# Attention norms one block later, last FFN channel blocks tile by tile, projections ahead of the value products

**Trace summary.** One profiled execution on the slowest core, in us unless ns is written; L12 is line 12 of the kernel. 1 busy time (PEld: TensorE's weight loads), 2 busy tenths in 40 slices (PEclk: granted clock), 3 DMA queues, 4 the chain that ended last, 5 costly groups with the idle time before them and its releaser, 6 DMA issues.

```text
span 2507.5 us, 36765 instructions; the slowest of 8 cores (2499.6 to 2507.5 us)
## 1 busy us (share of the span) xinstructions
PE 2355.5 (94%) x13314; PEld 1129.4 (45%) x13314; DVE 1210.4 (48%) x2360; ACT 1022.6 (41%) x1693; POOL 139.9 (6%) x165
## 2 busy tenths in 40 slices
PE   8999999899999999999998788877789999999999
PEld 3444444344444444444443454544454444444444
DVE  5655554575454531124444455655555464433344
ACT  4211111366777782247312666766662231011110
POOL 0000000410000000000001111111100000000000
PEclk9999999999999999999999999999999999999999
DMA  8222222435142341340112001110023312021203
GB/s 221 51 38 38 41 49 40 125 72 82 30 85 49 66 74 39 67 85 10 25 34 51 8 10 19 36 25 10 10 43 103 101 26 51 18 51 34 51 18 135
DMA packets 86506, 132.85 MB, mean 53 GB/s; under 512 B 71616, under 2 KB 72000, under 8 KB 74816
## 3 DMA queue, kind: packets, MB, share of 16 engines
q0 software_dynamic: 10512, 75.50, 16.8%
q1 hardware_dynamic: 75824, 55.00, 8.3%
HBM read 172.43 MB, written 16.78 MB: 75 GB/s over the span
## 4 chain that ended last, share of the span: by engine, by line
PE 84%; DVE 7%; POOL 2%; issue 2%; ACT 2%; DMA 1%; SPq 0%; DVEq 0%; POOLq 0%; ACTq 0%
PE pw L645 24%; PE pw L623 11%; PE pw L1157 9%; PE pw L897 8%; PE pw L1134 6%; PE pw L895 4%; PE pw L1599 4%; PE pw L1536 4%; POOL nsq L1810 2%; PE pw L1368 2%; PE pw L1850 2%; PE pw L1532 2%; PE pw L1568 2%; DVE qraw L1695 1%; DMA RT<-rets 1%
## 5 line engine op out<-in xcount | busy, mean ns | idle before, releaser
L645 PE MATMUL pw<-hT,wbuf 128*128 128x512 bf16 x2816 | 653.4, 380 | 3.7 <-DVE hT L552 3.2
L645 PEld LDWEIGHTS pw<-hT,wbuf 128*128 128x128 bf16 x2816 | 275.7, 98 | 338.0 <-issue 7.8
L663 ACT ACTIVATE sgf<-pw 128x512 f32<-128x512 f32 x176 | 104.9, 597 | 730.2 <-PE pw L645 730.2
L623 PE MATMUL pw<-uu,wbuf 128*128 128x512 bf16 x1408 | 351.0, 382 | 9.1 <-DVE xT L748 9.1
L1665 ACT ACTIVATE ET<-pw 128x1024 bf16<-128x1024 f32 x224 | 220.3, 1021 | 76.1 <-PE pw L1568 76.0
L725 DVE TENSOR_TENSOR uu<-pw,sgf 128x512 bf16<-128x512 f32 x176 | 121.6, 692 | 242.8 <-PE pw L645 236.6
L897 PE MATMUL pw<-wbuf,hT 128*128 128x512 bf16 x1024 | 232.7, 381 | 4.0 <-DVE Tm L1010 4.0
L623 PEld LDWEIGHTS pw<-uu,wbuf 128*128 128x128 bf16 x1408 | 137.7, 98 | 178.8 <-issue 17.5
L1599 PE MATMUL pw<-Vd,ET 128*128 128x129 bf16 x2176 | 167.5, 224 | 11.5 <-DVE dU L1713 10.4
L748 DVE SCALAR_TENSOR_TENSOR xT<-pw,xT 128x512 f32<-128x512 f32 x192 | 130.3, 688 | 96.1 <-PE pw L623 93.3
L1134 PE MATMUL pw<-hT,wbuf 128*128 128x512 bf16 x704 | 166.3, 379 | 0.0
(11 more groups left out here) (169 smaller groups left out, 2767.2 us busy)
## 6 DMA issues: line engine op xcount, KB each, us to landing
wbuf<-w_in POOLq DMA_DIRECT2D x26, 1024.0 KB, 10.3
wbuf<-w_ffn_in POOLq DMA_DIRECT2D x21, 1024.0 KB, 9.8
wbuf<-w_ffn_out POOLq DMA_DIRECT2D x10, 1024.0 KB, 9.1
xT<-x SPq DMA_DIRECT2D x8, 1024.0 KB, 13.1
xs<-xT SPq DMA_DIRECT2D x4, 2048.0 KB, 8.2
wbuf<-w_br_ret POOLq DMA_DIRECT2D x4, 1024.0 KB, 8.9
wbuf<-w_mem_kv POOLq DMA_DIRECT2D x4, 1024.0 KB, 9.2
x2l<-xs SPq DMA_DIRECT2D x2, 2048.0 KB, 15.7
```

Source lines behind the costliest of these rows:

```text
L623: mm = pe.matmul(bk(bank), lhsT=wt[:, r * 1024 + c * 128:r * 1024 + (c + 1) * 128], rhs=uu[uu_slot(*u)][:, :], start=r == 0, stop=r == len ...
L645: mm = pe.matmul(bk(bank_), lhsT=wt[:, o:o + 128], rhs=hs(t, k), start=k == 0, stop=k == KC - 1)
L663: act.activation(out=sgf[g % 3][:, :], in_=bk(bank), func=AF.Silu)._wait_ge(*fin.at(tag, b, t, j, 0)).then_inc(*silu.up(tag, b, t, j))
```

**Old kernel.**

| what | value |
|---|---|
| time, median of 3 (range) | 2512.17 us (2511.57 to 2513.93) |
| profiled execution: its time; span of its slowest core | 2508.65 us; 2507.5 us |
| TensorE matmul busy | 2355.5 us (94%) |
| VectorE busy | 1210.4 us (48%) |
| ScalarE busy | 1022.6 us (41%) |
| GpSimd busy | 139.9 us (6%) |
| chain that ended last, by engine | PE 84%, DVE 7%, POOL 2%, issue 2%, ACT 2%, DMA 1% |

**Reference program.**

```python
def reference(x, mem, ...):                       # x (8, 2048, 1024)
    x = x + 0.5 * swiglu_ffn(rms_norm(x, g_ffn1), w_ffn1_in, w_ffn1_out)      # D_FF 2816
    h = rms_norm(x, g_mix)
    rq, rk, rv, rg, dq, dk, dv, mq, gates = split(h @ w_in)                   # 13312 columns
    ret = rms_norm(retention(rq, rk, rv, positions)) * silu(rg)               # 4 heads, chunks of 128
    dqn = rms_norm(dq.reshape(B, S, 8, 2, 64), g_diff_q)                      # 8 heads, 2 maps of 64
    dkn = rms_norm(dk.reshape(B, S, 8, 2, 64), g_diff_k)
    dif = diff_attention(dqn, dkn, dv, lam)       # causal: softmax(map 0) - lam * softmax(map 1), times v
    dif = rms_norm(dif, g_diff_out) * (1 - lam_init)
    mo  = memory_attention(...)                   # 256 memory tokens
    gt = sigmoid(gates)
    y = gt[0] * (ret @ w_br_ret) + gt[1] * (dif @ w_br_diff) + gt[2] * (mo @ w_br_mem)
    x = x + y @ w_o
    return x + 0.5 * swiglu_ffn(rms_norm(x, g_ffn2), w_ffn2_in, w_ffn2_out)
```

**Change tried.**

- The FFN's blocks 9 and 10 run tile by tile instead of block by block, so output units of the last pair start earlier. The square sums and norms for the mixers move with them: tiles 0 and 1 in FFN 1, tiles 2 and 3 in the first retention unit, and the scaled inputs of tiles 1, 2 and 3 in the first three units.
- In an attention block the half projections stand between the scores and the value products, and the norm matmul of a projection that ended in the block before stands behind all value products. ScalarE does Ln in that block and Exp in the next, VectorE scales in the block after that. VectorE's copy of a projection becomes the first thing of the next block (after a scaling that is due), which is still behind the tail pieces of the projection's own block.
- Filler is spread evenly over a head's 18 blocks, at most two halves in one; two projections move from the lead-in into head 0, and the gate units of head 7 are partly moved to heads 4 to 6. The lead-in uses four PSUM banks, not two.

```diff
 def ffn_cells(tag):
-    cells = [(b, t) for b in range(11) for t in range(NT)]
+    cells = [(b, t) for b in range(9) for t in range(NT)] + [(b, t) for t in range(NT) for b in (9, 10)]
...
 def att_pre():
-    return [("dv", 0, c, 0) for c in range(16)] + [("qk", 0, t, w) for t in range(3) for w in (1, 0)]
+    dv = [("dv", 0, c, 0) for c in range(16)]
+    qk = [[("qk", 0, t, w) for w in (1, 0)] for t in range(2)]
+    return dv[:10] + qk[0] + dv[10:12] + qk[1] + dv[12:]
+
+def att_groups(h):
+    qk = [[("qk", h + 1, t, 1), ("qk", h + 1, t, 0)] for t in range(NT)] if h < 7 else []
+    if h == 0:
+        return [("qk", 0, t, w) for t in (2, 3) for w in (1, 0)] + sum(qk, [])
+    if h < 4:
+        lo, hi = ((0, 5), (5, 10), (10, 16))[h - 1]
+        dv = [("dv", 1, c, 0) for c in range(lo, hi)]
...
+    gd = [("gd", j // 2, j % 2, 0) for j in range(8)]
+    if h == 7:
+        return gd[3:]
+    return qk[0] + qk[1] + gd[h - 4:h - 3] + qk[2] + qk[3]
 
 def att_fill():
...
+    fill, end, order = [[] for _ in range(NBLK)], {}, []
     for h in range(8):
...
+        todo = deque((u, i) for u in att_groups(h) for i in range(2))
+        n, given = len(todo), 0
+        for j in range(18):
+            b = h * 18 + j
+            goal = min(n, 2 * j + 2) if h == 0 and j < 4 else min(n, -(-n * (j + 1) // 18))
+            while todo and given < goal and len(fill[b]) < 2:
...
+                    if old is not None and old[0] == "qk" and end[old] > b - 2:
+                        break
...
+    MIX_ONES = {12: 0, 20: 1}
...
-                if tag == "f1" and b == 5 and c == 5 and t:
-                    pe_ones("mix", t - 1, 0)
+                if tag == "f1" and b == 5 and 8 * t + c in MIX_ONES:
+                    pe_ones("mix", MIX_ONES[8 * t + c], 0)
...
 # pe_ret
-                if u == 0 and i == 3:
-                    pe_ones("mix", 3, 0)
+                if u == 0 and i in (1, 6):
+                    pe_ones("mix", 2 if i == 1 else 3, 0)
...
 # dve_ret
-                if u == 0 and i == 1:
-                    dve_mix_sum(3)
-                if u == 0 and i >= 4:
-                    dve_h("mix", 2, i - 4)
-                if u == 1 and i >= 4:
-                    dve_h("mix", 3, i - 4)
+                if u == 0 and i in (0, 4):
+                    dve_mix_sum(2 if i == 0 else 3)
+                if u < 3 and 2 <= i < 10:
+                    dve_h("mix", u + 1, i - 2)
...
 # pe_att
         for b in range(NBLK + 1):
             if b < NBLK:
                 pe_att_scores(b)
-            fill = list(FILL[b]) if b < NBLK else []
-            norm, owed = owed, [u for u, half in fill if half == 1 and u[0] == "qk"]
-            early = []
+            for u, half in FILL[b] if b < NBLK else ():
+                pe_att_proj(u, half)
             for n in (2 * b - 2, 2 * b - 1) if b else ():
                 pe_att_pv(n)
-                if n % 2 == 0:
-                    for u in norm:
-                        pe_att_norm(u)
-                    norm = []
-            for u in norm:
-                pe_att_norm(u)
-            for u, half in fill:
-                pe_att_proj(u, half)
+            for u in ENDED[b - 1]:
+                if u[0] == "qk":
+                    pe_att_norm(u)
...
 # act_att
-            for u in owed:
-                act_att_norm(u)
-            owed = [u for u, half in (FILL[b] if b < NBLK else ()) if half == 1 and u[0] == "qk"]
+            for u in ENDED[b - 2]:
+                if u[0] == "qk":
+                    act_att_rs(u)
+            for u in ENDED[b - 1]:
+                if u[0] == "qk":
+                    act_att_ln(u)
...
 # dve_att
         for b in range(NBLK + 1):
+            for u in ENDED[b - 3]:
+                if u[0] == "qk":
+                    dve_att_normed(u)
+            for u in ENDED[b - 1]:
+                dve_att_copy(u)
             for n in (2 * b - 2, 2 * b - 1) if b else ():
                 h, qt, p = PAIRS[n]
                 if p == qt:
                     for q in range(2):
                         dve_att_out(h, qt, q)
-            for u in soon[:len(soon) if b else 2]:
-                dve_att_normed(u)
             for piece in TAILS[b]:
                 dve_att_piece(*piece)
-            soon = []
-            for u, half in FILL[b] if b < NBLK else ():
-                if half == 1:
-                    dve_att_copy(u)
-            soon = [u for u, half in (FILL[b - 1] if b else ()) if half == 1 and u[0] == "qk"]
```

More of the change, by code:

```diff
@@ L146, in att_pre @@
 def att_pre():
-    return [("dv", 0, c, 0) for c in range(16)] + [("qk", 0, t, w) for t in range(3) for w in (1, 0)]
+    dv = [("dv", 0, c, 0) for c in range(16)]
[8 more added lines that the diff above has]
+        dv = [("dv", 1, c, 0) for c in range(lo, hi)]
+        if h == 3:
+            return dv[:3] + qk[0] + dv[3:4] + qk[1] + dv[4:5] + qk[2] + dv[5:] + qk[3]
+        return qk[0] + dv[:1] + qk[1] + dv[1:3] + qk[2] + dv[3:4] + qk[3] + dv[4:]
+    gd = [("gd", j // 2, j % 2, 0) for j in range(8)]
+    if h == 7:
+        return gd[3:]
+    return qk[0] + qk[1] + gd[h - 4:h - 3] + qk[2] + qk[3]
@@ L151, in att_fill @@
 def att_fill():
-    fill = [[] for _ in range(NBLK)]
-    dv = deque(("dv", 1, c, 0) for c in range(16))
+    fill, end, order = [[] for _ in range(NBLK)], {}, []
     for h in range(8):
[L156 to L171, removed]
@@ L172, in att_fill @@
-    return fill
+        todo = deque((u, i) for u in att_groups(h) for i in range(2))
[4 more added lines that the diff above has]
+            while todo and given < goal and len(fill[b]) < 2:
+                u, i = todo[0]
+                if i == 0:
+                    old = order[-2] if len(order) >= 2 else None
+                    if old is not None and old[0] == "qk" and end[old] > b - 2:
+                        break
+                    order.append(u)
+                else:
+                    before = [x for x in order if x[0] == "qk" and x != u][-2:]
+                    if u[0] == "qk" and len(before) == 2 and end[before[0]] > b - 2:
+                        break
+                    end[u] = b
+                fill[b].append(todo.popleft())
+                given += 1
@@ L175, in loads @@
+        assert not todo, h
+    return fill, end
 def loads(f1_b0):
@@ L689, in act_ffn @@
                     late_sq = (t, c)
-                    if c == 6 and t:
-                        act_norm("mix", t - 1)
+                    if 8 * t + c - 1 in MIX_ONES:
+                        act_norm("mix", MIX_ONES[8 * t + c - 1])
                 continue
@@ L750, in dve_ffn @@
                 if tag == "f1" and b == 5:
[L751 to L754, removed]
+                    if 8 * t + c + 2 in MIX_ONES:
+                        dve_mix_sum(MIX_ONES[8 * t + c + 2])
+                    if 14 <= 8 * t + c < 22:
+                        dve_h("mix", 0, 8 * t + c - 14)
                 continue
@@ L906, in pe_ret_scores @@
             pe.wait_ge(*r_sd.at(u - 1, 3))
+        else:
+            pe.wait_ge(*nln.at("mix", 3))
         for c in range(4):
@@ L993, in act_ret @@
                 act_ret_proj(u, i)
-                if u == 0 and i == 3:
+                if u == 0 and i == 1:
+                    act_norm("mix", 2)
+                if u == 0 and i == 10:
                     act_norm("mix", 3)
@@ L1039, in dve_ret @@
         dve.wait_ge(*sp_ld.at("keep"))
-        late = [("sum", 3)] + [("h", 2, k) for k in range(KC)] + [("h", 3, k) for k in range(KC)]
         for u in range(NU):
@@ L1503, in dve_mm_between, with att_before @@
             dve_mem_out(NW - 1)
-    PRE, FILL = att_pre(), att_fill()
-    FORDER = [u for u in PRE] + [u for f in FILL for u, i in f if i == 1]
-    FBANK = {u: 6 + n % 2 for n, u in enumerate(FORDER)}
+    PRE, (FILL, FEND) = att_pre(), att_fill()
+    ENDED = {b: [u for u in FEND if FEND[u] == b] for b in range(-3, NBLK + 4)}
+    FORDER = PRE + list(FEND)
+    FBANK = {u: 4 + n % 4 for n, u in enumerate(PRE)}
+    FBANK.update((u, 6 + n % 2) for n, u in enumerate(FEND))
     QK = [u for u in FORDER if u[0] == "qk"]
+    def att_before(bank, u=None):
+        n = FORDER.index(u) if u else len(PRE)
+        had = [x for x in FORDER[:n] if FBANK[x] == bank]
+        return had[-1] if had else None
     def v4(g):
@@ L1520, in pe_att_proj @@
         out = bk(FBANK[u])
-        n = FORDER.index(u)
-        if half == 0 and n >= 2:
-            pe.wait_ge(*att_freed(FORDER[n - 2]))
+        old = att_before(FBANK[u], u)
+        if half == 0 and old is not None:
+            pe.wait_ge(*att_freed(old))
         if kind == "dv":
@@ L1594, in pe_att_pv @@
                     pe.wait_ge(*d_u.at(*((h, qt - 1) if qt else (h - 1, 7)), q))
+                elif kt == 0:
+                    pe.wait_ge(*att_freed(att_before(4 + q)))
                 for m in range(2):
@@ L1611, in pe_att @@
     def pe_att():
-        owed = []
         for j, u in enumerate(PRE):
@@ L1615, in pe_att @@
```

(60 more changed lines are left out.)

**After the run.** Faster: a run takes 2.6% less time than it did.

The changed kernel takes 0.9744 of the time of the kernel before (95% interval 0.972 to 0.9767). It ran in 2446.80 and 2447.82 us, against a median of 2511.87 us before. The profiled execution took 2447.82 us, its slowest core 2446.7 us.

The account below looks back on a forecast made before the run. TensorE was taken to bound the kernel; 52 (norm's wait) + 5 (slow matmuls) - 8 (other waits) + 11 (seam) = 60 us saved, so 2452 us, between 2425 and 2480.

Parts of the forecast that it names:

- TensorE bounds the kernel, and it loses 77.5 us in attention to one wait: Attention: TensorE, which bounds the kernel, stands 77.5 us, 55 times, at the norm matmul for GpSimd's square.
- 52 of the 77.5 us come off, 25 stay: Attention: of the norm matmul's 77.5 us of waiting for the square, an estimated 25 us stay and 52 go.
- Short waits end, long ones lose about 1 us each: Attention's norm waits: those in blocks without tail pieces should end, those in blocks with them shrink about 1 us each.
- Another half projection and more value products between a projection and its norm: Attention blocks: a half projection (1.03 us) and further value products (about 1 us) come between projection's end and norm matmul.
- 5 us for matmuls that no longer run slowly: TensorE, with less idle time, gains an estimated 5 us from matmuls no longer running slowly after a wait.
- Other waits grow by 8 us: Attention: waits for VectorE's copies of the products and for ScalarE's exponentials may grow by 8 us as blocks shorten.
- 11 us at the seam from FFN 1 to retention: Seam from FFN 1 to retention: TensorE's waits for residual adds (9.1 us) and sums shrink, giving 11 us back.
- The second FFN and the lead-in give about 0: Second FFN and attention's lead-in: the change should give about 0 us there.
- Scores wait 0.6 us for the exponentials in each block, 86 us: Attention, strongest rival: Ln ahead of exponentials delays scores 0.6 us in 144 blocks, 86 us, bringing 2538 us; slower 0.04.

**Why the prediction was right, and where steps of it were not.**

**Main cause.** The largest part of the gain is the place of one matmul. In an attention block the norm matmul of a projection stood between the two halves of the value products and waited there for GpSimd's square, 77.5 us in all. Behind both halves it waits 31.6 us. The move alone, made in the kernel before, brought the wait to 41.4 us, attention with its merge from 658.2 to 629.1 us, and the time to 0.9904 (0.988 to 0.9928). That is 29.1 of the 37.1 us that the whole change takes off attention. Put back between the halves in the changed kernel, it raised the wait to 61.2 us and the time to 0.9846 of the kernel before, where the changed kernel stands at 0.9744. With both old orders of TensorE put back (norm between the halves, projections behind the products) and all else changed, attention takes 665.4 us, more than before. The other two gains are each a part by itself: the FFN order 0.9953, one line of the output projection 0.9949, both run alone in the kernel before. In the traces the three parts make 29.1 us in attention, 10.8 us by which attention starts earlier, and 12.3 us in the output projection: 52.2 of 60.8 us. Nearly all the rest, 8.0 us, lies in attention, in parts that were not run apart from each other. By the ratios the three are worth 24.1, 11.8 and 12.8 us of 64.3, each with a 95% interval of 4 to 6 us to either side.

**"TensorE bounds the kernel, and it loses 77.5 us in attention to one wait": right.** The time followed that wait.

**"52 of the 77.5 us come off, 25 stay": nearly, in part by luck.** 45.9 came off, 31.6 stayed, but not the ones that were forecast, as the next step shows.

**"Short waits end, long ones lose about 1 us each": this step failed.** The prediction parted the waits into short ones, where VectorE's copy of the projection and GpSimd's square merely take longer than TensorE's work in between, and long ones, where VectorE's tail pieces delay the copy. Of the waits over 2 us, 14 with 37.6 us in all, only 3 with 8.3 us are left. Of those under 1 us, 31 with 25.2 us, 18 with 10.4 us are left; of those between, 10 with 14.7 us, 9 with 13.0 us. So the short kind did not end, and the long kind gave 29.3 us, the larger part, where the prediction had some 14 us (14 waits, 1 us each). The reading that fits is that VectorE's late work starts when the value products end, with the copies of a finished query tile and its tail pieces, so the time left to VectorE counts from there, and a norm matmul behind all products of the following block leaves it half a block's products more. The order of the code bears this out: between the end of a block's products and the next block's norm matmul stand one block's half projections and its scores, whether the projections come first or last; only the norm's place adds products to that. That VectorE's work ahead of the copy sets the long waits was read from the timelines and not tested by moving the copy. That the long waits go with the norm's place was shown by the four orders of TensorE in the changed kernel: 12 or 13 waits over 2 us with the norm between the halves, projections last or first, and 4 or 3 with it behind. With the norm's move alone in the kernel before, 7 with 17.6 us were left, so the other parts of the change help as well. The three that are left stand at the same place of heads 4, 5 and 6, and the copy there still starts behind tail pieces and the scaling of an earlier projection.

**"Another half projection and more value products between a projection and its norm": the half projection hardly counts.** The prediction took both as equal parts of the slack. With the norm behind the products, projections ahead or last make 621.1 or 623.0 us of attention, a difference of 1.9 us (3.8 us by the medians of the eight cores). On the slowest cores projections ahead take 15.9 us off the norm's wait there, and 14.4 us come back as other waits and busy time of TensorE. Only with the norm between the halves are they worth more, 26.9 us (665.4 to 638.5). The two reorderings are substitutes: either alone takes off 26.9 or 42.4 us, both together 44.3.

**"5 us for matmuls that no longer run slowly": right.** TensorE's busy time in attention fell from 457.1 to 452.3 us, with the granted clock in the blocks at 0.98 after 0.96. In the trace of before, matmuls of 512 columns that mostly read 379 ns read up to 634 ns behind long waits.

**"Other waits grow by 8 us": too low.** The wait for the copies of the products grew by 9.7 us, that for the exponentials by 2.7 us, 12.4 us in all.

**"11 us at the seam from FFN 1 to retention": right in sum, by two opposite terms.** FFN 1 gave 16.1 us: the seven waits for residual adds (9.1 us) and two for the square sums (2.7 us) are gone, and TensorE is busy 4.1 us less (482.7 to 478.6). The stretch from retention to attention gave 4.8 us back. The timeline of the changed kernel shows a new wait:

```profile
494.80 8.14 POOL L603 TENSOR_TENSOR acc<-acc,sqf 128x512 f32<-128x512 f32 x5 [6.50 <-ACT sqf L596]
```

```profile
501.18 0.63 ACT L596 ACTIVATE sqf<-xT 128x512 f32<-128x512 f32 x1 [1.04 <-POOL acc L603]
501.71 0.67 ACT L568 ACTIVATE nrs<-pw,epsc 128x512 f32<-128x512 f32 x1
502.42 0.63 ACT L570 ACTIVATE nrs<-nrs 128x512 f32<-128x512 f32 x1
502.95 0.67 ACT L985 ACTIVATE vR<-pw,keep_sb 128x512 bf16<-128x512 f32 x1
```

ScalarE's squares of the last tile go at the pace of GpSimd's adds (five in 8.14 us), and the first copy of a retention value stands behind them on ScalarE, until 502.95. TensorE needs its bank and waits 4.1 us. With the FFN part alone in the kernel before that wait is the same 4.1 us, so it belongs to this part of the change.

**"The second FFN and the lead-in give about 0": the output projection, which the prediction left out, gave 12.3 us.** The second FFN did give nothing (460.4 us before, 460.3 after the output projection's last matmul began). But the change also moves ScalarE's norm in the output projection from behind channel block 2 of the next tile to behind block 1, and the prediction has no term for this line, which the diff shown leaves out. The 8.5 us that TensorE waited there for a norm stood in the trace of before. The kernel before, ScalarE and TensorE in the output projection:

```profile
1995.24 0.63 ACT L531 ACTIVATE nsq<-x2l 128x512 bf16<-128x512 f32 x1 [3.25 <-DVE x2l L1862]
1995.89 1.28 ACT L545 ACT_TABLE_LOAD   x1
1997.19 0.69 ACT L545 ACTIVATE nrs<-pw,epsc 128x512 f32<-128x512 f32 x1
```

```profile
1998.02 0.38 PE L524 MATMUL pw<-nsq,cbf_sb 128*128 128x512 bf16 x1 [3.65 <-ACT nrs L545]
1998.23 3.18 PE L1850 MATMUL pw<-Ysum,wbuf 128*128 128x512 bf16 x8
```

ScalarE idles 3.25 us until it can square channel block 2, and only then loads a table (1.28 us) and does Ln, while TensorE stands still for 3.65 us. Behind it eight matmuls take 3.18 us (granted clock 0.59 from 1998.0 to 2001.6 us); eight such matmuls from 1990.53 take 1.89 us (granted clock 1.00). One block earlier the norm is done while TensorE works, and all three such waits vanish. The Trainium skill, page "ScalarE: Activation LUTs", section "What ACT_TABLE_LOAD costs", gives about 1283 ns for the load and a drain of about 1380 ns with each switch. The trace agrees with the load; of the drain it shows nothing: the load starts 0.02 us after the square's end, and Ln 0.02 us after the load's (1995.89 + 1.28 = 1997.17).

The lead-in became shorter too, 35.4 us up to the first scores after 43.8, but 3.5 us of that are two projections that moved into the blocks. Most of the rest is a gain that the prediction put at nothing: TensorE's four waits of 0.87 us for ScalarE's Ln in the lead-in are gone; waits of the same kind, 3.5 us in all, come back elsewhere in attention.

**"Scores wait 0.6 us for the exponentials in each block, 86 us": did not come.** Their wait is 10.9 us in all. The sum, 60 us forecast against 60.8 in the trace, was met by luck: attention's shortfall (49 forecast, 37.1 measured) and the unforeseen output projection (0 forecast, 12.3 measured) cancel. What holds of the mechanism is that TensorE bounds the kernel and that the norm's wait was the largest gain.

**What to carry to other kernels.**

Where an engine waits for a chain through others, ask what the chain itself starts from. Here the late waits began with VectorE's work on a finished query tile, and moving the norm matmul past the rest of the products took 29.1 us off attention by itself, while putting a projection in between as well was worth 1.9 to 3.8 us more. Two moves that fill the same gap are substitutes; try each alone before adding them up. Go through all waits of the bounding engine in each stage that a diff touches, a one-line move included: here one line was worth as much as the whole reordering of the FFN.

**What the runs showed of the hardware that was not expected.**

VectorE operations with both inputs in SBUF were held up while GpSimd read SBUF. In the changed kernel the piece that squares a 128x128 tile takes 0.29 us alone and 0.96 us beside GpSimd's square:

```profile
1606.87 0.29 DVE L1774 SCALAR_TENSOR_TENSOR dn<-dU 128x128 bf16<-128x128 f32 x1
...
1608.81 0.96 DVE L1774 SCALAR_TENSOR_TENSOR dn<-dU 128x128 bf16<-128x128 f32 x1
```

The square runs from 1608.58 to 1609.62, and the piece ends at 1609.77. At the seam from FFN 1 to retention two adds of VectorE, from 494.99 us, took 3.29 us beside GpSimd's square sums, where two such adds took 1.28 us from 502.94 us, when the sums had ended. VectorE's products with one input in PSUM took 0.68 us beside the same sums (from 499.88 us), as they did ahead of them (0.68 us from 492.59 us). The Trainium skill says this in "SBUF — State Buffer", section "Who interferes with whom": a VectorE instruction with two SBUF inputs contends with a GpSimd instruction that reads SBUF, and issue order decides which of them blocks. These rows agree: the piece was issued 0.23 us after GpSimd's square had begun, and it was the piece that took longer. No run changed this overlap, so its part in the waits stays open.
